# A fused three-block network in fp32 split arithmetic: where square sums, flips, pair copies and weight splits stand in the engines' orders

## The diff under test

- `FLIP_AT` goes from 13 to 12: the two flips of V stand behind block 12, ahead of block 13.
- Banks 6 and 7 are used by the first two items of the first unit (with their usual waits) and no longer by items 1 and 2 of the second, whose `free` is four lower. `in2` has no spare banks any more.
- In `in2` the squares are added by TensorE: `add_column` accumulates eight matmuls by ones in bank 5, four at k = 4, one each at k = 5 and 6, two at k = 7, and the sums are closed behind item 0 of the last k instead of item 2. VectorE's seven additions go.
- The masking of `WS` moves from the experts' end to behind `row_roots(True, in2)`.
- `pair_out` moves from behind `max_of(h + 1)` to behind the second `low_ahead` of the head.
- In `proj2` the splits of `out2`'s tiles are made one in each group; the low part of the third comes after the last group.

```diff
-FLIP_AT = 13
+FLIP_AT = 12
...
-            if len(units) == 1:
-                for it, bank in zip(items[1:], spare):
+            if n < WCOL // P:
+                for it, bank in zip(items, spare):
                     it["bank"] = bank
-                    it["free"] = 0
...
+            if units and len(units) == 1:
+                for it in items[1:1 + len(spare)]:
+                    it["free"] -= 4
...
-    in2 = plan.dense(4608, lambda n: ["lat"], flips=[(FLIP_AT, "v"), (21, "vs")], spare=(6, 7))
+    in2 = plan.dense(4608, lambda n: ["lat"], flips=[(FLIP_AT, "v"), (21, "vs")])
...
+            def add_column(c):
+
+                pe.wait_ge(S("x_squared"), c + 1)
+                pe.matmul(ps[:, 5, 0:T], ones, SQ[:, c, :], start=(c == 0), stop=(c == KD - 1), skip_group_check=True)
...
-                    if k == KD - 1 and i == (2 if units is in2 else 0):
-                        column_sums(two)
+                    if units is in2 and i == 2 and 4 <= k < KD - 1:
+                        for c in range(4) if k == 4 else [k - 1]:
+                            add_column(c)
+                    if k == KD - 1 and i == 0:
+                        if units is in2:
+                            for c in range(KD - 2, KD):
+                                add_column(c)
+                        column_sums(two, units is not in2)
...
-                high_parts(starts["out2"] + min(2 * i + 1, 3))
+                high_parts(starts["out2"] + i + 1)
...
-            waits("sgu_in", 48)
-            link(tt(WS, WS, C("tri").unsqueeze(1).broadcast_to([P, ATT, P]), ALU.mult))
...
-                    add_scaled_square(i - 2, GF2_IN2)
-            for c in range(1, KD):
-                if c > 1:
-                    waits("sum1", c - 1)
-                mark(tt(SQ[:, 0, :], SQ[:, 0, :], SQ[:, c, :], ALU.add), "sum1")
+                    add_square(i - 2, GF2_IN2, rows=False)
             row_roots(True, in2)
+
+            waits("sgu_in", 48)
+            link(tt(WS, WS, C("tri").unsqueeze(1).broadcast_to([P, ATT, P]), ALU.mult))
...
-                    if h >= 2 and h % 2 == 0:
-                        pair_out(h // 2 - 1)
                     low_ahead(shares(units)[h][0])
                     if h + 1 < ATT:
                         divide(h + 1)
                     between(h)
                     low_ahead(shares(units)[h][1])
+                    if h >= 2 and h % 2 == 0:
+                        pair_out(h // 2 - 1)
...
-                    low_parts(starts["out2"] + 2 * i - 1, "ff1")
+                    low_parts(starts["out2"] + i, "ff1")
```

More of the change, by code:

```diff
@@ L658, in _, with column_sums @@
             sums = [0, 0]
[L660 to L664, removed]
+            def add_column(c):
+                pe.wait_ge(S("x_squared"), c + 1)
+                pe.matmul(ps[:, 5, 0:T], ones, SQ[:, c, :], start=(c == 0), stop=(c == KD - 1), skip_group_check=True)
+            def column_sums(two, rows=True):
+                if rows:
+                    sums[0] += KD - 1
+                    pe.wait_ge(S("sum1"), sums[0])
+                    m = pe.matmul(ps[:, 5, 0:T], ones, SQ[:, 0, :], start=True, stop=True)
                 if two:
@@ L1489, in mark, with add_square @@
                 ins.then_inc(S(name), 1)
-            def add_scaled_square(c, gain2):
+            def add_square(c, gain2=None, rows=True):
                 x_squares[0] += 1
                 waits("x_squared", x_squares[0])
-                if c == 0:
+                if gain2 is not None and c == 0:
                     mark(ts(SUM2, SQ[:, 0, :], col(gain2, 0), None, ALU.mult), "sum2")
-                else:
+                elif gain2 is not None:
                     waits("sum2", made["sum2"])
                     mark(stt(SUM2, SQ[:, c, :], col(gain2, c), SUM2, ALU.mult, ALU.add), "sum2")
[L1501 to L1508, removed]
+                if rows and c > 0:
                     if c > 1:
```

## The program it belongs to

```python
# block 1: two mixers, then 16 experts whose weights are streamed from HBM (first_block)
# block 2
h = rmsnorm(x, g_mix) * (1 + scale1) + shift1
q, k, v, u, vs, ga, gb = jnp.split(h @ w_in, splits, axis=-1)          # 4608 columns: "in2"
y_attn = moba_attention(q, k, v) @ w_proj_attn                         # 8 heads, one causal block of 256
y_sgu = spatial_gating(gelu(u), gelu(vs), g_sgu, w_sgu, b_sgu) @ w_proj_sgu      # "proj2"
x = x + gate1 * ((sigmoid(ga) * y_attn + sigmoid(gb) * y_sgu) @ w_out)           # "out2"
x = x + gate2 * (square(relu(norm(x) @ w_ff1)) @ w_ff2)                          # "ff1", "ff2"
# block 3, two layers
proj = (rms_norm_3(x, g) * (1 + scale) + shift) @ w_in                 # 4096 columns: "in3"
mix = concat([dilated_attention(q, k, v) * silu(g_att), gated_conv]) @ w_out     # "out3"
x = x + gate * rms_norm_3(mix, post_norm_g)
```

## Where the time went without the edit

| what | value |
|---|---|
| median of 3 runs | 2395.96 us (2389.73 to 2396.58) |
| profiled execution, its own time | 2389.73 us |
| its span, first to last instruction | 2387.6 us |
| TensorE busy | 1858.6 us, 78% of the span |
| VectorE busy | 735.8 us, 31% |
| ScalarE busy | 538.3 us, 23% |
| chain that ended last | DMA 46%, TensorE 44%, VectorE 5%, ScalarE 3% |
| mean granted TensorE clock | 0.773 of 2.4 GHz |

### One profiled run, no edit

The page is one execution under the profiler, slowest core; times in us unless marked ns, Lnnn a source line. Parts: engine busy times, 40 slices in busy tenths (PEclk is TensorE's granted clock), DMA queues, the critical chain, the costliest instruction groups (busy, mean ns, idle before and its releaser), DMA issues.

```text
span 2387.6 us, 34411 instructions
## 1 busy us (share of the span) xinstructions
PE 1858.6 (78%) x14680; PEld 1126.4 (47%) x14680; DVE 735.8 (31%) x1170; ACT 538.3 (23%) x860; POOL 54.3 (2%) x70
## 2 busy tenths in 40 slices
PE   5999887676666666766676667667799999999897
PEld 3786752211221122112211211221788899988886
DVE  4216630000000000000000000010655786667767
ACT  3431221000000000000000000000474564464553
POOL 0005000000000000000000000000000000000000
PEclk8999987755665676566657755665899999999998
DMA  8757579999999999999999999999643555743531
GB/s 358 264 196 270 193 304 393 425 425 426 425 426 425 425 426 426 426 425 426 426 426 425 425 425 426 425 426 426 226 133 124 170 173 187 223 147 120 161 102 62
DMA packets 153198, 760.52 MB, mean 319 GB/s; under 512 B 9720, under 2 KB 96504, under 8 KB 99481
## 3 DMA queue, kind: packets, MB, share of 16 engines
q1 hardware_dynamic: 149448, 754.07, 79.2%
q10 hardware_dynamic: 3664, 5.24, 0.6%
HBM read 756.13 MB, written 3.14 MB: 318 GB/s over the span
## 4 chain that ended last, share of the span: by engine, by line
DMA 46%; PE 44%; DVE 5%; ACT 3%; issue 2%; SPq 0%; DVEq 0%; ACTq 0%
PE ps L633 17%; DMA ring<-in_w_exp_down 16%; DMA ring<-in_w_exp_up 15%; DMA ring<-in_w_exp_gate 14%; PE ps L897 7%; PE ps L1020 4%; PE ps L585 3%; PE ps L910 2%; PE ps L552 2%; DMA ring<-in_w_in 1%; PE ps L1002 1%; PE ps L783 1%; DVE ring_lo L1403 1%; PE ps L627 1%; PE ps L964 1%
## 5 line engine op out<-in xcount | busy, mean ns | idle before, releaser
L897 PE MATMUL ps<-ring,arena 128*32 128x352 f32 x4096 | 622.9, 755 | 241.1 <-DMA ring<-in_w_exp_gate 134.1
L897 PEld LDWEIGHTS ps<-ring,arena 128*32 128x32 f32 x4096 | 147.2, 153 | 703.5 <-DMA ring<-in_w_exp_up 257.8
L910 PE MATMUL ps<-ring,arena 128*32 128x256 f32 x2816 | 237.4, 492 | 176.5 <-DMA ring<-in_w_exp_down 129.9
L1403 DVE TENSOR_TENSOR ring_lo<-ring,w_hi 128x1024 fp32r<-128x1024 f32 x220 | 267.7, 1220 | 162.1 <-ACT w_hi L1060 161.0
L633 PE MATMUL ps<-u_hi,w_hi 128*128 128x258 f32 x960 | 278.3, 290 | 3.3 <-DVE ring_lo L1403 3.2
L633 PE MATMUL ps<-u_hi,ring_lo 128*128 128x258 f32 x960 | 272.4, 284 | 0.0
L633 PE MATMUL ps<-u_lo,w_hi 128*128 128x258 f32 x960 | 272.4, 284 | 0.0
L1748 DVE TENSOR_TENSOR arena<-arena,ps 128x704 f32<-128x704 f32 x15 | 13.3, 888 | 776.3 <-PE ps L897 776.3
L910 PEld LDWEIGHTS ps<-ring,arena 128*32 128x32 f32 x2816 | 99.5, 136 | 323.1 <-DMA ring<-in_w_exp_down 183.7
L1060 ACT ACTIVATE w_hi<-ring 128x1024 fp32r<-128x1024 f32 x220 | 230.3, 1050 | 92.7 <-PE ps L1020 36.2
L633 PEld LDWEIGHTS ps<-u_hi,w_hi 128*128 128x128 f32 x960 | 183.1, 191 | 14.4 <-DVE ring_lo L1403 8.8
(11 more groups left out here) (258 smaller groups left out, 1945.3 us busy)
## 6 DMA issues: line engine op xcount, KB each, us to landing
ring<-in_w_exp_gate SPq DMA_DIRECT2D x128, 1408.0 KB, 10.7
ring<-in_w_exp_up SPq DMA_DIRECT2D x128, 1408.0 KB, 10.9
ring<-in_w_exp_down SPq DMA_DIRECT2D x112, 1536.0 KB, 11.5
ring<-in_w_ada SPq DMA_DIRECT2D x48, 1536.0 KB, 8.7
ring<-in_w_in SPq DMA_DIRECT2D x38, 1536.0 KB, 7.2
ring<-in_w_ff SPq DMA_DIRECT2D x18, 1536.0 KB, 7.1
ring<-in_w_out SPq DMA_DIRECT2D x8, 1536.0 KB, 7.3
ring<-in_w_exp_down SPq DMA_DIRECT2D x16, 512.0 KB, 10.5
```

What stands on the lines that cost most here:

```text
L897: m = pe.matmul(ps[32 * j:32 * j + 32, 2 * (k // 8) + i, 0:FJ // 2], XCUR[:, k % 8, :], ring[:, s, at:at + FJ // 2], start=(k % 8 == 0), s ...
L910: m = pe.matmul(ps[32 * j:32 * j + 32, 4, 0:T], HIDT[:, c, :], ring[:, s, at:at + T], start=(c == 0), stop=(c == FC - 1), skip_group_check ...
L1403: tt(slot(c["u"], KD, c["w"], of=ring_lo)[:, :, at], slot(c["u"], KD, c["w"])[:, :, at], w_hi[:, s % HI, :, :].bitcast(F32), ALU.subtract) ...
```

## Expected

TensorE, running nearly without a break from 1700 us on, was taken to bound the last 700 us. Terms 3.7 - 1.1 + 8.5 + 20.2 + 3.5 = 34.8, plus 5 for the clock, gave +40: 2434 us, range 2414 to 2452.

## Timing with the edit

Change in run time: +2.3%.

| what | before | after |
|---|---|---|
| median of four runs | 2394.72 us (2389.73 to 2396.58) | 2447.63 us (2445.28 to 2451.76) |
| ratio | | 1.0226 (1.0205 to 1.0248) |
| span of the profiled execution | 2387.6 us | 2443.0 us |
| mean granted TensorE clock | 0.773 | 0.766 |

The change makes the kernel slower by 53 us. I had said 40 (2434 us, range 2414 to 2452).

The account below looks back on a forecast made before the run.

Parts of the forecast that it names:

- the likeliest case: Whole kernel: all waits plus 5 us for the clock, 2434 us, own range 2424 to 2446; chance 0.60.
- every new wait drops the clock: Rival for TensorE's new waits: nine at 3 us of clock each, 27 instead of 5, about 2458 us; chance 0.10.
- if the clock falls behind most of them: Stated sign that the prediction is wrong: TensorE's granted clock falls behind most of the new waits.
- The clock: TensorE's granted clock: drops after two or three shorter waits, less what the flips save, +5 us; bounds -3 and +27.
- Entry of `in2`: Start of `in2`: norm 0.9 us later, masking multiply 1.2, TensorE then waits 2.4 at the second unit; +3.7 us.
- Flips: Flips of V ahead of block 13, before `values(0)`: -0.35 us in each of three layers, -1.1.
- Pair copy: `values(h)` at heads 2, 4, 6 waits for the later copy: +8.5 us in `in2`, +20.2 in `in3`.
- `proj2` to `out2`: VectorE's last split of `out2`'s third block comes later, so `out2` starts later: +3.5 us.
- Banks: Banks 6 and 7 in `ff1` and `in3`: older users are long evacuated, nothing new waits, 0.
- The clock holds: Rival: the waits alone, and the drop at `values(0)` of `in2` gone; about 2427 us; chance 0.15.
- Half hidden: Rival: half of the pair waits hidden as VectorE and ScalarE catch up in the pauses; about 2420 us; chance 0.11.
- No slower: Rival: the wait of `values(h)` is already met by an earlier copy; 2396 to 2402 us; chance 0.04.

Follow-up runs that it names:

- run 3: The changed kernel with TensorE's waits for the pair copy filled by matmuls whose result is overwritten: 2428.82 us, ratio 1.0129 to the kernel before.
- run 6: The kernel before with only the entry of `in2` changed (column sums on TensorE, no spare banks there, masking of WS moved): 2400.16 us, ratio 1.0021.
- run 2: The kernel before with only `pair_out` moved behind the second `low_ahead`: 2438.64 us, ratio 1.0190.
- run 5: The kernel before with only `FLIP_AT = 12`: 2388.23 us, ratio 0.9978.
- run 7: The kernel before with only the masking of WS moved behind the norm of `in2`: 2396.33 us, ratio 1.0014.
- run 8: The kernel before with only the splits of `out2`'s tiles spread one to a group of `proj2`: 2398.91 us, ratio 1.0023.
- run 9: The kernel before with `pair_out` moved only as far as ahead of `between(h)`, in front of the second `low_ahead`: 2403.68 us, ratio 1.0035.
- run 10: The kernel before with `FLIP_AT = 12` and nine matmuls whose result nobody reads ahead of each `out3`: 2383.88 us, ratio 0.9962.
- run 4: The changed kernel with the waits for the pair copy filled only by half with such matmuls: 2431.37 us, ratio 1.0175 to the kernel before.

## Looking back

### Why the prediction was right or wrong

**What bounds: right.** TensorE's order set the end of the last 700 us. The sum of the terms without the clock was 34.8, and every wait it rests on was found at its place, but for the 0.9 us before `values(0)`.

**The range held, the likeliest case didn't.** 2447.63 lies within the stated 2414 to 2452, but above the 2424 to 2446 of the case that I gave 0.60, on the side of the rival that I gave 0.10. And the prediction named its own sign of being wrong, "if the clock falls behind most of them": it fell behind all nine waits at L964, and behind ten of the eleven new waits in all. That the range held in spite of it owes something to luck, since the flips gave back more than I had counted.

**The clock: wrong, and this is the term that failed.** I had +5, for "drops after two or three of the shorter waits". The stretches give 55.2 - 34.8 = 20.4 us. All nine waits for the copy were followed by a slower clock, and the one ahead of `out2` too. I had held against this rival that the new waits follow full blocks. They do, and run 3 shows that it doesn't help: with the pauses filled and nothing else changed, 19 us came back. Expecting two or three drops from one case for it and one against, both in the earlier trace rows, was a choice without a ground; the upper bound of 27 was nearer. The rival "every new wait drops the clock" (2458) had the mechanism right and the size somewhat too high; the clock that the flips saved, some 8 us by the stretches, isn't in it.

**Entry of `in2`: nearly right.** 3.7 forecast, 3.8 found without the clock; the wait of 2.4 was 2.64. In the changed kernel VectorE read the norm at 1704.77, where I had 1703.05, and the last instruction of VectorE ahead of every scaled row was the masking, at 1708.61, as said. What goes beyond the forecast in it (14.8 us behind the layer's first matmul, before 12.5, where I had 0.9 more) and the other 1.5 us are clock: the first 5.1 us of the layer ran at 0.50, where it was 0.74. What slowed them is not settled. In run 6 the start is as before and the norm 0.8 us later, as worked out, and instead the 6 us behind the wait ran at 0.72; the entry takes 38.5 us there as well. I had overlooked one thing: with the additions on VectorE the norm was read 12.5 us behind the first matmul whether TensorE's first 8 us ran at 0.66 or 0.82 (runs 2, 5, 7 to 10), and with the sums on TensorE it was read after 13.4 to 14.8, later the slower TensorE started.

**Flips: wrong in a step, small in size.** I had put block 12's high part (1.05 us) between its evacuation and the flips' copies, and kept a wait of 0.9 before `values(0)`. ScalarE in order of time, kernel after:

```profile
1742.70 0.51 ACT L1096 ACTIVATE arena<-TMP 128x256 f32<-128x256 f32 x1
1743.12 1.06 ACT L1262 ACTIVATE arena<-ps 128x512 f32<-128x512 f32 x2
```

The flips (L1262) are copied right behind the evacuation; the high part is made ahead of it. `values(0)` waits for nothing: block 13 ends at 1746.51 and it starts within 0.1 us. The wait of 2.10 before the first flip came as said; in `in2` the 6 us behind it ran at 0.72. With the later wait goes the half clock behind it, 0.50 over 6 us in `in2` and 0.54 in the second layer before. Stretches: -8.8 us where I had -1.1; alone it measured -5 (run 5).

**Pair copy: waits right, total too small.** 8.5 and 10.1 a layer were the waits; the stretches are 17.4, 16.2 and 18.0. In `in2` three waits with 3 us of slow clock each make the 17.4. In the first layer of `in3` the split that `out3` needs comes 18.9 us later, 10.1 of it waits by my sum. The wait ahead of `out3` shrinks from 4.35 to 2.56 us, and in this layer `out3`'s first 72 matmuls then run in 8.6 us and not in 11.3, which gives 2.7 back; in the second layer they take 9.9 where they took 10.1, and nearly nothing comes back. VectorE at that place, kernel after, is the last step of my sum, 7.37 us of which 5.1 count:

```profile
2218.00 1.22 DVE L1417 TENSOR_TENSOR ring_lo<-ring,w_hi 128x1024 fp32r<-128x1024 f32 x1
...
2219.92 0.42 DVE L1946 TENSOR_TENSOR arena<-ps,arena 128x256 f32<-128x256 f32 x1
...
2226.84 0.43 DVE L1566 TENSOR_TENSOR TMP<-ps,rs 128x258 f32<-128x258 f32 x1 [6.50 <-PE ps L635]
...
2235.15 1.21 DVE L1417 TENSOR_TENSOR ring_lo<-ring,w_hi 128x1024 fp32r<-128x1024 f32 x1
```

That 5.1 of the 7.37 count is borne out by run 3, where the clock stays whole: from the start of `values(6)` to `out3` it takes 14.15 us, before 16.08, so 1.9 us of the wait are taken up, where I had 2.2. In the rows above the split of the block (2218.00), the copy (2219.92) and `values` at 2220.49 stand in a row: TensorE waits for VectorE, and then VectorE 6.50 us for TensorE.

**`proj2` to `out2`: right.** 3.5 forecast, 3.81 found; 1.8 more are clock.

**Banks: nothing, as counted.** No new wait stands in `ff1` or `in3` for it. The +1.5 us between `out2` and `in3` lie in a stretch at half clock in `ff1`, behind a wait of 2.02 us that the kernel before has as well (2.05, followed by 1.00). The banks alone weren't tried, nor were the column sums apart from `in2`'s spare banks.

**The other rivals.** "The clock holds" (2427) fell with the stretches; run 3 comes near its number (2428.82) once the pauses for the copy are filled, though behind the wait ahead of `out2` the clock still fell there (0.50). "Half hidden" fell: each wait has its full length. "No slower" fell: `values` waits at every head 2, 4 and 6.

### What to carry to other kernels

A copy that frees a buffer belongs ahead of whatever its engine does in step with the engine that waits for it: behind the scale and split of the next block it cost 45 us of 2394, in the middle of them (run 9) some 8, ahead of them nothing. On the engine that sets the end, price a new pause of 2 us or more at its length and, until a run says otherwise, at up to 3 us of half clock on top; matmuls whose result nobody reads take that second part away where the pause itself can't go. And before a short piece of work is placed between two others in an engine's queue, read the order in the rows, since the high part that I had placed behind an evacuation stood ahead of it.

### What the runs showed of the hardware

- Pauses of 2.1 us and more in the midst of full blocks could be followed by a stretch at 1.2 GHz: behind each of nine in the changed kernel, behind six of nine with the pair copy alone. It followed one of 1.80 us as well (0.72), and none of six of 1.18 to 1.53 us (all in run 4).
- The same pause isn't always followed by the same clock. The 2.49 us before `values(0)` in `in2` were followed by 0.50 in the kernel before and by a full clock in run 2, whose instructions up to there are the same; the entry's 2.64 us by 1.00 in the changed kernel and its 2.65 by 0.72 in run 6. So the clock's term of one execution can differ by some us from that of another, and why it fell behind the waits of 2.13 us in the changed kernel and not in run 2 stays open. The stretch of run 2:

```profile
1744.00:1750.00 6.00, 5.98 (x40) 5.07 (x41) 2.15 (x6) 3.29 (x7) 0.00 (x0) 1.00 0.00 0
```

- A pause of 7.37 us cost no more clock (0.61 over 6 us) than one of 2.13 (0.58) or 3.32 (0.50).
- An fp32 matmul of 128x256, which is two records, takes 0.44 us at the full clock when they stand one behind the other: 32 records in 7.07 us (run 3).
